# Where three engines do the side work of a feed-forward block: GpSimd's halves of the weights, the residual scaling and the closing norm's sums of squares

## The chip, the cores and the metric

The kernel runs on one core of a Trainium2 chip. A core has five engines that run side by side and meet only at semaphores: TensorE (PE in the profile, its weight loads PEld), VectorE (DVE), ScalarE (ACT), GpSimd (POOL) and SyncE (SP, which here only starts transfers). The metric is the device time of one execution in microseconds (us).

## What is computed

One layer of a streaming encoder over 1024 prompt frames and 32 sample frames (T = 1056 columns in all): an attention and mLSTM sub-layer, and then the channel sub-layer, which is all that the change touches. Cut to it:

```python
def conv_ffn(h, conv_buf, w_up, b_up, conv_w, conv_b, w_down):
    u = h @ w_up + b_up
    ctx = jnp.concatenate([conv_buf.astype(u.dtype), u], axis=1)
    uc = conv_b + sum(conv_w[j] * ctx[:, j:j + T] for j in range(CONV_W))
    a, g = jnp.split(uc, 2, axis=-1)
    return (a * jax.nn.gelu(g)) @ w_down, ctx[:, T:]
...
    x = layer_norm(ALPHA * x + g1 * (merged @ prm['w_out']), prm['ln1_w'], prm['ln1_b'])
    h = x * (1 + sc2) + sh2
    f, conv_new = conv_ffn(h, conv_buf, prm['w_up'], prm['b_up'], prm['conv_w'], prm['conv_b'], prm['w_down'])
    x = layer_norm(ALPHA * x + g2 * f, prm['ln2_w'], prm['ln2_b'])
```

D_MODEL is 1024, D_FF is 2816, so `w_up` has 44 blocks of 128 output channels, an `a` block and a `g` block for each of 22 pairs.

## The kernel before

**Precision.** Every product is made of three matmuls of rounded halves (high by high, high by low, low by high). So each weight must be split before TensorE can use it: a CAST that rounds it (the high half, line 508) and a TENSOR_TENSOR that subtracts (the low half, line 510). Both are GpSimd's work, in `round_unit`; weights arrive by DMA in `w_raw`, two panels deep.

**The feed-forward block.** The first three pairs (pi = 0 to 2) are plain products in six panels (`SINGLES`), split by `split`. From pi = 3 (`PAIR0`) on, `up_pair` forms a pair by a Strassen-Winograd scheme in seven terms, A11, S2, S1, S3, A12, A22, S4 (for pi = 3 in the order A11, S2, A12, S3, S1, A22, S4), 24 matmuls of 264 columns each. S1 to S4 are sums of weight quarters, each formed from the last, so GpSimd makes A11, S1, S2, S3, A12, A22, S4 strictly in that order: for an S a sum (line 518), a CAST and a subtraction. For A12 and A22 ScalarE does the CAST's work (`plain_high`, line 1371), and GpSimd only subtracts once `a_hi` says so. Units of half a panel lie in five slots of `w_unit`; a unit waits (`unit_free`) until the unit five places before it has been read. After each two pairs, TensorE multiplies by two panels of `w_down` (`down`, 24 tiles of 6 matmuls, line 935), and DVE adds each tile to the residual `x_c` (`down_take`, line 2011). The residual was scaled by DVE before (`residual_scale`, line 1922, eight instructions in four calls).

**ScalarE beside it** runs one hand-written order: for a pair it copies the A11 term (`first_take`, 1364), takes the finished x banks after A12 (`x_take`, 1377), does the convolution's first tap (`up_tap`, 1391), gelu (1396) and rounding (`ffn_round`, 1406). Ahead of pi = 3 the same queue makes the inputs of the scheme (`h2_full`, `sums_high`, `t1_high`) and takes the banks of the six plain panels (`up_take`, 1356).

**The closing norm** goes by three column ranges n = 0, 1, 2 of 352 columns and eight rows m of 128 channels. For each (m, n): DVE takes the tile, GpSimd adds it to a running sum (line 591), ScalarE squares it (1319) into one of two slots, DVE adds the square to a second running sum (`ln_add_square`, 1859) one step later. When both sums of a range are whole, TensorE averages them over the channels (`ln_means`, 863 and 866), which stands in its queue behind the first three tiles of the next range; from n = 1 on DVE also normalises the range before, two instructions of 704 columns for each of m = 3 to 6 (`ln_pair`, 1877 and 1879).

Nothing is reordered by a scheduler: each engine runs what the source says in that order.

## Time and profile before

| | us |
|---|---|
| median of 3 runs | 1894.92 |
| lowest, highest | 1891.34, 1895.84 |
| the profiled execution, whole | 1895.71 |
| its span in the trace | 1893.9 |
| TensorE busy | 1813.9 (96%) |
| VectorE busy | 1130.8 (60%) |
| GpSimd busy | 862.4 (46%) |
| ScalarE busy | 608.7 (32%) |
| granted TensorE clock, mean | 0.981 |

A row of a timeline has the start, the length, engine, line, operation and what was written from what; the bracket behind it is the idle time of the engine just before, and who ended it. A wait row has who waited for whom, the sum, how often and the longest. The feed-forward block begins at about 1100 us of the span, its pairs run from 1207 to 1803 us, the closing norm from about 1820 us to the end.

### The profile page before, as it was taken

What the parts mean: (1) busy time and instruction counts of PE and PEld (TensorE: products, weight loads), DVE (VectorE), ACT (ScalarE), POOL (GpSimd) and SP (SyncE); (2) the same over time, 40 slices, a digit from 0 to 9 for tenths busy, and PEclk for the clock granted to TensorE, in tenths of its full rate; (3) what the DMA queues carried; (4) which work ended last, traced back from release to release, by engine and by line L of the source; (5) the groups of instructions that cost most, each with busy time, mean ns of one, the idle gap of its engine ahead of it and who ended that gap; (6) DMA issues with size and microseconds to landing.
All of it is one profiled execution on the core that took longest, in us unless ns stands there. A gap on an engine that the chain in (4) does not pass through costs nothing.

```text
span 1893.9 us, 30909 instructions
## 1 busy us (share of the span) xinstructions
PE 1813.9 (96%) x12255; PEld 1737.0 (92%) x12255; DVE 1130.8 (60%) x2002; ACT 608.7 (32%) x1375; POOL 862.4 (46%) x605
## 2 busy tenths in 40 slices
PE   7999999999999999999999996889999999999984
PEld 6999888888999999899999996889999999999983
DVE  4837875773322324364345869675676668666687
ACT  3213444433222323342111685122222222322345
POOL 0332212212222222133336357297778778877851
PEclk9999999999999999999999998899999999999997
DMA  9443321114334334265333001011111111101112
GB/s 389 167 145 107 120 85 69 57 57 136 97 107 125 123 107 121 84 230 182 125 125 102 12 12 49 23 46 45 45 46 68 39 53 45 68 23 68 45 34 83
DMA packets 78903, 173.44 MB, mean 92 GB/s; under 512 B 9300, under 2 KB 42452, under 8 KB 78632
## 3 DMA queue, kind: packets, MB, share of 16 engines
q1 hardware_dynamic: 55112, 119.63, 18.8%
q10 hardware_dynamic: 23648, 51.84, 7.7%
q8 instruction: 97, 1.59, 0.4%
q14 instruction: 46, 0.38, 0.1%
HBM read 139.21 MB, written 32.24 MB: 91 GB/s over the span
## 4 chain that ended last, share of the span: by engine, by line
PE 84%; DVE 6%; POOL 2%; ACT 2%; DMA 2%; DVEq 2%; issue 2%; ACTq 0%; SPq 0%; POOLq 0%
PE acc L607 37%; PE px L889 12%; PE acc L889 7%; PE px L935 6%; PE acc L935 4%; PE px L854 2%; PE px L678 1%; PE acc L854 1%; PE px L878 1%; PE px L707 1%; PE px L690 1%; PE px L704 1%; PE px L780 1%; PE px L779 1%; PE px L778 1%
## 5 line engine op out<-in xcount | busy, mean ns | idle before, releaser
L607 PE MATMUL acc<-x_hilo_a,w_hilo 128*128 128x352 f32 x4032 | 664.3, 324 | 2.6 <-ACT x_c L1037 1.7
L607 PEld LDWEIGHTS acc<-x_hilo_a,w_hilo 128*128 128x128 f32 x4032 | 643.1, 188 | 10.8 <-issue 10.0
L485 POOL CAST w_hilo<-w_raw 128x1024 fp32r<-128x1024 f32 x73 | 84.8, 1162 | 732.7 <-PE acc L607 624.8
L510 POOL TENSOR_TENSOR w_unit<-w_raw,w_unit 128x512 fp32r<-128x512 f32 x116 | 171.5, 1478 | 70.6 <-ACT w_unit L1371 61.7
L487 POOL TENSOR_TENSOR w_hilo<-w_raw,w_hilo 128x1024 fp32r<-128x1024 f32 x73 | 189.0, 2589 | 5.8
L935 PE MATMUL px<-ffn_act,w_unit 128*128 128x352 f32 x900 | 152.0, 324 | 0.6 <-issue 0.5
L935 PEld LDWEIGHTS px<-ffn_act,w_unit 128*128 128x128 f32 x900 | 145.6, 189 | 1.6 <-issue 1.4
L889 PE MATMUL px<-x_hilo_a,w_unit 128*128 128x264 f32 x1128 | 145.2, 284 | 0.2 <-POOL w_unit L510 0.2
L1774 DVE SCALAR_TENSOR_TENSOR c_state<-c_state,stage,px 128x257 f32<-128x257 f32 x36 | 17.4, 482 | 206.9 <-PE px L780 206.9
L889 PEld LDWEIGHTS px<-x_hilo_a,w_unit 128*128 128x128 f32 x1128 | 140.5, 188 | 0.3 <-issue 0.3
L889 PE MATMUL px<-h_sums,w_unit 128*128 128x264 f32 x828 | 109.2, 287 | 3.5 <-POOL w_unit L510 3.5
L889 PEld LDWEIGHTS px<-h_sums,w_unit 128*128 128x128 f32 x828 | 105.1, 191 | 3.7 <-issue 3.7
L935 PE MATMUL acc<-ffn_act,w_unit 128*128 128x352 f32 x540 | 96.2, 332 | 9.3 <-issue 7.2
L1094 ACT ACTIVATE stage<-acc 128x352 f32<-128x352 f32 x123 | 55.3, 455 | 152.4 <-PE acc L607 148.0
L935 PEld LDWEIGHTS acc<-ffn_act,w_unit 128*128 128x128 f32 x540 | 90.3, 195 | 11.1 <-issue 9.0
L889 PE MATMUL acc<-x_hilo_a,w_unit 128*128 128x264 f32 x696 | 92.6, 289 | 5.8 <-POOL w_unit L510 5.8
L1079 ACT ACTIVATE probs<-probs,neg_max 128x192 f32<-128x192 f32 (+3 forms) x136 | 58.8, 433 | 121.5 <-DVE exp_sink L1647 121.5
L2011 DVE SCALAR_TENSOR_TENSOR x_c<-px,mod,x_c 128x352 f32<-128x352 f32 (+1 forms) x201 | 88.0, 482 | 11.8 <-PE px L935 11.1
L889 PEld LDWEIGHTS acc<-x_hilo_a,w_unit 128*128 128x128 f32 x696 | 89.4, 193 | 5.9 <-ACT u_row_g L1364 5.9
L1597 DVE CUSTOM_DVE_ANT_0 stage<-adaT_ring,silu_bc 128x1024 f32<-128x1024 f32 x64 | 87.0, 1396 | 2.4 <-issue 1.9
L510 POOL TENSOR_TENSOR w_unit<-w_sum,w_unit 128x512 fp32r<-128x512 f32 x57 | 83.6, 1467 | 4.6
L508 POOL CAST w_unit<-w_raw 128x512 fp32r<-128x512 f32 x78 | 73.3, 940 | 26.0 <-issue 11.1
(319 smaller groups left out, 3037.4 us busy)
## 6 DMA issues: line engine op xcount, KB each, us to landing
w_raw<-in_w_panels SPq DMA_DIRECT2D x141, 512.0 KB, 3.3
z_spill<-stage ACTq DMA_DIRECT2D x41, 528.0 KB, 2.7
adaT_ring<-in_w_adaT SPq DMA_DIRECT2D x32, 512.0 KB, 4.5
stage<-z_spill ACTq DMA_DIRECT2D x20, 528.0 KB, 4.8
ada_ring<-in_w_ada SPq DMA_DIRECT2D x16, 512.0 KB, 13.3
zc<-z_spill SPq DMA_DIRECT2D x8, 1024.0 KB, 9.8
x_c<-in_x SPq DMA_DIRECT2D x8, 528.0 KB, 14.9
x_c<-in_x ACTq DMA_DIRECT2D x8, 528.0 KB, 4.0
```

The lines of the kernel that those rows point to most:

```text
L485: nc.gpsimd.tensor_copy(to[:, 0, :], raw[:, s, :]).then_inc(w_hi, 1)
L487: nc.gpsimd.tensor_tensor(to[:, 1, :], raw[:, s, :], to[:, 0, :].bitcast(F32), ALU.subtract).then_inc(w_ready, 1)
L508: nc.gpsimd.tensor_copy(to[:, 0, :], src).then_inc(w_hi, 1)
L510: nc.gpsimd.tensor_tensor(to[:, 1, :], src, to[:, 0, :].bitcast(F32), ALU.subtract).then_inc(w_ready, 1)
L607: last = mm(acc[:, n, 0:NW], whl[:, slot, wi, k * P:(k + 1) * P], rhs[:, xi, k, n * NW:(n + 1) * NW], start=(k == 0 and j == 0), stop=(k = ...
L854: last = mm(to, w[:, wi, k * P:(k + 1) * P], XA[:, xi, k, n * NW:(n + 1) * NW], start=(k == 0 and j == 0), stop=(k == KT - 1 and j == 2))
L889: last = mm(to, w[:, wi, k * P:(k + 1) * P], x[:, xi, k, q * QN:(q + 1) * QN], start=(start and k == 0 and i == 0), stop=(k == KH - 1 and ...
L935: done = mm(to, w[:, wi, col:col + P], act[:, xi, k, n * NW:(n + 1) * NW], start=(first and k == 0 and q == 0), stop=(last and k == 1 and ...
L1079: A(pb[0:R, hh, j, 0:w], pb[0:R, hh, j, 0:w], ACT.Exp, bias=nmx[0:R, hh, j:j + 1], accum_out=rsum[0:R, hh, j:j + 1])
L1094: A(ST[:, slot, n * NW:(n + 1) * NW], acc[:, n, 0:NW], ACT.Copy).then_inc(acc_free[n], 1)
L1597: V.tensor_tensor_reduce(ST[:, 2 + s, 0:D], adaT[:, i, :], sbc[:, s, :], 1.0, 0.0, ALU.mult, ALU.add, ast[:, i, s:s + 1])
L2011: last = V.scalar_tensor_tensor(XC[:, m, a:b], src[:, a - n * NW:b - n * NW], mod[:, 5, m, s:s + 1], XC[:, m, a:b], ALU.mult, ALU.add)
```

## The change

Five edits, all in the feed-forward block and the norm behind it:

1. `UNIT_PREV`, a table: a unit takes the slot of the one held unit that TensorE reads first, not of the one five places before. Most units keep their predecessor; S4 follows S2 where it followed S1, the next pair's A11 follows S1 (for pi = 4, A12) where it followed S2.
2. ScalarE makes the high half of A11 as well, for every pair but the first; GpSimd's CAST of it goes. For an even pi (and 21) it stands in ScalarE's queue right behind `x_take` of the pair before, for an odd pi behind gelu.
3. The residual is scaled by ScalarE, eight instructions at three places, and DVE's eight go; each row's first take waits for it (`xc_rdy`).
4. ScalarE takes the banks of the plain panels earlier: `up_take(1, 2)` ahead of `h2_full(2)`, `up_tap(0, 1)` and `up_take(2, n)` ahead of `h2_full(3)`; and A12's high half of pi = 3 goes ahead of `t1_high(2)`.
5. In the closing norm GpSimd adds the squares too: the square of row m - 1 right behind the sum of row m. DVE's 19 additions go.

```diff
+def unit_places():
+    reads = [(item, part) for item in ITEMS[NSING:] for part in (terms(2 * item[1] + item[2]) if item[0] == "p" else (0, 1))]
+    slot, prev, held = {}, {}, {}
+    for r, unit in enumerate(UNIT_RING):
+        if r < NUNIT:
+            slot[unit], prev[unit] = r, None
+        else:
+            prev[unit] = min(held.values(), key=reads.index)
+            slot[unit] = slot[prev[unit]]
+        held[slot[unit]] = unit
+    return slot, prev
...
+        def plain_parts(pi):
+            return ("A12", "A22") if pi == PAIR0 else ("A11", "A12", "A22")
...
-                if unit[1] in ("A12", "A22"):
-                    pool.wait_ge(a_hi, 2 * (2 * unit[0][1] + unit[0][2] - PAIR0) + (1 if unit[1] == "A12" else 2))
+                pi = 2 * unit[0][1] + unit[0][2]
+                if unit[1] in plain_parts(pi):
+                    pool.wait_ge(a_hi, high_of(pi, unit[1]))
...
+            def add_square(m, n):
+                cols = slice(n * NW, (n + 1) * NW)
+                count = (KT - 1) * (NT + n) + m - 1
+                pool.wait_ge(ln_sq, rank(1, m, n) + 1)
+                pool.wait_ge(sq_used, count)
+                nc.gpsimd.tensor_tensor(lsum2[:, 1, cols], lsum2[:, 1, cols], sqslot(count), ALU.add).then_inc(sq_used, 1)
...
+                    if m > 1:
+                        add_square(m - 1, n)
+                add_square(KT - 3 if n == NT - 1 else KT - 1, n)
...
+            def residual_scale(k):
+                A(XC[:, k, :], XC[:, k, :], ACT.Identity, scale=der[:, 4, k:k + 1], bias=der[:, 5, k:k + 1]).then_inc(xc_rdy, 1)
...
-            h2_full(2)
             up_take(1, 2)
-            h2_full(3)
+            h2_full(2)
             up_tap(0, 1)
-            sums_high(2)
-            sums_high(3)
             for n in range(NT):
                 up_take(2, n)
+            h2_full(3)
+            sums_high(2)
             up_tap(1, 0)
+            sums_high(3)
             ffn_gelu(0)
...
             up_tap(1, 1)
+            for k in range(3):
+                residual_scale(k)
...
             ffn_gelu(1)
+            residual_scale(3)
             ffn_round(1)
...
-            for kt in range(KH):
-                t1_high(kt)
-                if kt == 1:
-                    ffn_gelu(2)
+            for k in range(4, KT):
+                residual_scale(k)
+            t1_high(0)
+            t1_high(1)
+            ffn_gelu(2)
+            plain_high(PAIR0, "A12")
+            t1_high(2)
+            t1_high(3)
             act.wait_ge(fc_in, 32)
             for pi in range(PAIR0, 2 * FF):
+                after_down = pi % 2 and PAIR0 < pi < 2 * FF - 2
                 if pi > PAIR0:
+                    if not after_down:
+                        plain_high(pi, "A11")
                     up_tap(pi - 1, 1)
                     up_tap(pi - 1, 0)
-                if pi % 2 and PAIR0 < pi < 2 * FF - 2:
+                if after_down:
                     ffn_gelu(pi - 1)
-                plain_high(pi, "A12")
+                    plain_high(pi, "A11")
+                if pi > PAIR0:
+                    plain_high(pi, "A12")
                 first_take(pi)
                 plain_high(pi, "A22")
...
             def down_row(j, m):
+                if j == 0:
+                    dve.wait_ge(xc_rdy, m + 1)
```

What stands in a row on the engines where the prediction looks. ScalarE between pair 5 and pair 6, before (`stage<-px` is `x_take` of pair 5, `conv_out` and `stage` its `up_tap`):

```order
L1377 ACTIVATE stage<-px,ffn_consts 128x264 [waits bk_ready4]
L1377 ACTIVATE stage<-px,ffn_consts 128x264 [waits bk_ready5]
L1385 ACTIVATE conv_out<-u_row_g 128x2 [waits bk_free7]
L1386 ACTIVATE conv_out<-u_row_g 128x2
L1391 ACTIVATE stage<-u_row_g,ffn_consts 128x1058 [waits pr_rdy]
```

and in the changed kernel:

```order
L1411 ACTIVATE stage<-px,ffn_consts 128x264 [waits bk_ready4]
L1411 ACTIVATE stage<-px,ffn_consts 128x264 [waits bk_ready5]
L1405 ACTIVATE w_unit<-w_raw 128x512 [waits term_rdy,raw_in1]
L1419 ACTIVATE conv_out<-u_row_g 128x2 [waits bk_free7]
L1420 ACTIVATE conv_out<-u_row_g 128x2
L1425 ACTIVATE stage<-u_row_g,ffn_consts 128x1058 [waits pr_rdy]
```

The A11 half of pair 6 (`w_unit<-w_raw`) now stands behind both takes of pair 5. GpSimd at the same place, from the low half of pair 5's S4 to the low half of pair 6's S2, before:

```order
L510 TENSOR_TENSOR w_unit<-w_sum,w_unit 128x512 [waits w_hi]
L508 CAST w_unit<-w_raw 128x512 [waits term_rdy,raw_in1,w_ready]
L510 TENSOR_TENSOR w_unit<-w_raw,w_unit 128x512 [waits w_hi]
L518 TENSOR_TENSOR w_sum<-w_raw 128x512 [waits raw_in0,w_ready]
L508 CAST w_unit<-w_sum 128x512 [waits term_rdy,w_sum]
L510 TENSOR_TENSOR w_unit<-w_sum,w_unit 128x512 [waits w_hi]
L518 TENSOR_TENSOR w_sum<-w_sum,w_raw 128x512 [waits w_ready]
L508 CAST w_unit<-w_sum 128x512 [waits bk_ready5,w_sum]
L510 TENSOR_TENSOR w_unit<-w_sum,w_unit 128x512 [waits w_hi]
```

and in the changed kernel:

```order
L534 TENSOR_TENSOR w_unit<-w_sum,w_unit 128x512 [waits w_hi]
L534 TENSOR_TENSOR w_unit<-w_raw,w_unit 128x512 [waits a_hi,term_rdy,w_ready,raw_in1]
L542 TENSOR_TENSOR w_sum<-w_raw 128x512 [waits raw_in0,w_ready]
L532 CAST w_unit<-w_sum 128x512 [waits term_rdy,w_sum]
L534 TENSOR_TENSOR w_unit<-w_sum,w_unit 128x512 [waits w_hi]
L542 TENSOR_TENSOR w_sum<-w_sum,w_raw 128x512 [waits w_ready]
L532 CAST w_unit<-w_sum 128x512 [waits bk_ready5,w_sum]
L534 TENSOR_TENSOR w_unit<-w_sum,w_unit 128x512 [waits w_hi]
```

One CAST has gone, and the first instruction of the pair waits for `a_hi`, ScalarE's word. GpSimd in the closing norm's first range, where before stood one sum and `x6` of the next:

```order
L591 TENSOR_TENSOR ln_sums_last<-x_c 128x352 [waits w_ready,r_rdy]
L591 TENSOR_TENSOR ln_sums_last<-ln_sums_last,x_c 128x352 [waits s1_add,r_rdy] x6
L591 TENSOR_TENSOR ln_sums_last<-x_c 128x352 [waits r_rdy]
L591 TENSOR_TENSOR ln_sums_last<-ln_sums_last,x_c 128x352 [waits s1_add,r_rdy] x6
L591 TENSOR_TENSOR ln_sums_last<-x_c 128x352 [waits r_rdy]
```

and in the changed kernel, the end of that range and the start of the next:

```order
L622 TENSOR_TENSOR ln_sums_last<-ln_sums_last,x_c 128x352 [waits s1_add,r_rdy]
L614 TENSOR_TENSOR ln_sums_last<-ln_sums_last,stage 128x352 [waits sq_used,ln_sq]
L622 TENSOR_TENSOR ln_sums_last<-ln_sums_last,x_c 128x352 [waits s1_add,r_rdy]
L614 TENSOR_TENSOR ln_sums_last<-ln_sums_last,stage 128x352 [waits sq_used,ln_sq] x2
L622 TENSOR_TENSOR ln_sums_last<-x_c 128x352 [waits r_rdy]
```

Sums and squares alternate: 14 instructions for each of the first two ranges where 7 were, 10 for the last where 5 were.

## Rows read from the trace of the kernel before

**Rows 1.** The page, part 1: busy us, share, instructions.

```profile
PE 1813.9 (96%) x12255; PEld 1737.0 (92%) x12255; DVE 1130.8 (60%) x2002; ACT 608.7 (32%) x1375; POOL 862.4 (46%) x605
```

**Rows 2.** Waits of PE: who, for whom, us in total, times, longest.

```profile
PE acc L889 <- POOL w_unit L510: 10.3, 2, 5.8
PE acc L878 <- ACT stage L1356: 9.8, 1, 9.8
PE acc L935 <- issue: 7.2, 1, 7.2
PE px L863 <- POOL ln_sums_last L591: 6.9, 2, 3.9
PE px L889 <- POOL w_unit L510: 3.6, 2, 3.5
PE px L1000 <- POOL ln_sums_last L591: 2.6, 1, 2.6
```

**Rows 3.** Timeline of PE, 1120 to 1300 us.

```profile
1181.37 5.62 PE L935 MATMUL acc<-ffn_act,w_unit 128*128 128x352 f32 x18 [7.18 <-issue]
...
1218.94 5.62 PE L889 MATMUL acc<-x_hilo_a,w_unit 128*128 128x264 f32 x24 [5.75 <-POOL w_unit L510]
```

**Rows 4.** Timeline of POOL, the last two panels split.

```profile
1138.29 2.70 POOL L487 TENSOR_TENSOR w_hilo<-w_raw,w_hilo 128x1024 fp32r<-128x1024 f32 x1
...
1154.83 2.73 POOL L487 TENSOR_TENSOR w_hilo<-w_raw,w_hilo 128x1024 fp32r<-128x1024 f32 x1
```

**Rows 5.** Groups by line, 1050 us on: busy us, mean ns.

```profile
L1922 DVE TENSOR_SCALAR x_c<-x_c,der 128x1056 f32<-128x1056 f32 x8 | 10.6, 1369 | 0.0
```

**Rows 6.** Timeline of ACT, `first_take` of pair 3.

```profile
1217.26 0.65 ACT L1364 ACTIVATE u_row_g<-acc 128x264 f32<-128x264 f32 x2
```

**Rows 7.** Timeline of POOL, 1299 to 1314 us: pair 6's units.

```profile
1299.27 1.29 POOL L510 TENSOR_TENSOR w_unit<-w_raw,w_unit 128x512 fp32r<-128x512 f32 x1
...
1306.98 1.29 POOL L510 TENSOR_TENSOR w_unit<-w_sum,w_unit 128x512 fp32r<-128x512 f32 x1
...
1309.70 1.53 POOL L508 CAST w_unit<-w_raw 128x512 fp32r<-128x512 f32 x1
1311.30 2.19 POOL L510 TENSOR_TENSOR w_unit<-w_raw,w_unit 128x512 fp32r<-128x512 f32 x1
```

**Rows 8.** Timeline of ACT, 1300 to 1311 us.

```profile
1302.37 0.48 ACT L1377 ACTIVATE stage<-px,ffn_consts 128x264 f32<-128x264 f32 x1 [0.99 <-PE px L889]
...
1310.26 0.61 ACT L1371 ACTIVATE w_unit<-w_raw 128x512 fp32r<-128x512 f32 x1
```

**Rows 9.** Timeline of PE, pair 6's S2.

```profile
1310.91 3.09 PE L889 MATMUL px<-h_sums,w_unit 128*128 128x264 f32 x24
```

**Rows 10.** Timeline of DVE, pair 5's convolution.

```profile
1308.72 2.03 DVE L1945 SCALAR_TENSOR_TENSOR stage<-u_row_g,ffn_consts,stage 128x1058 f32<-128x1058 f32 x1
```

**Rows 11.** Windows: length, busy of PE, PEld, DVE, ACT, POOL, PEclk, DMA, GB/s.

```profile
1822.00:1824.00 2.00, 1.85 (x11) 1.85 (x12) 1.59 (x4) 1.38 (x3) 0.94 (x1) 1.00 0.13 39
...
1833.00:1834.00 1.00, 1.00 (x5) 1.00 (x4) 0.32 (x2) 0.90 (x4) 0.95 (x1) 0.50 0.00 0
...
1870.00:1871.00 1.00, 0.80 (x2) 0.50 (x2) 1.00 (x2) 0.06 (x1) 0.05 (x1) 0.51 0.41 155
```

**Rows 12.** Tile `ln_sums_last`, 1820 to 1875 us: ns min/median/max, first and last start.

```profile
L1859 DVE TENSOR_TENSOR ln_sums_last<-ln_sums_last,stage x19: 526/586/1322, 1823.7 to 1873.0; 128x352 f32<-128x352 f32 x19
L591 POOL TENSOR_TENSOR ln_sums_last<-ln_sums_last,x_c x16: 924/988/1107, 1824.0 to 1869.1; 128x352 f32<-128x352 f32 x16
```

**Rows 13.** Timeline of POOL, six running sums of range 0.

```profile
1824.03 6.94 POOL L591 TENSOR_TENSOR ln_sums_last<-ln_sums_last,x_c 128x352 f32<-128x352 f32 x6
```

**Rows 14.** Timeline of DVE, the takes of rows 4 and 5 of range 1.

```profile
1840.37 0.58 DVE L2011 SCALAR_TENSOR_TENSOR x_c<-acc,mod,x_c 128x352 f32<-128x352 f32 x1
...
1844.09 0.58 DVE L2011 SCALAR_TENSOR_TENSOR x_c<-acc,mod,x_c 128x352 f32<-128x352 f32 x1
```

More of the change, by code:

```diff
@@ L95, with terms @@
 UNIT_RING = [unit for unit in UNITS if unit[0][0] == "p" or unit[0][1] < FF - 1]
-UNIT_SLOT = {unit: r % NUNIT for r, unit in enumerate(UNIT_RING)}
+def terms(pi):
+    return ("A11", "S2", "A12", "S3", "S1", "A22", "S4") if pi == PAIR0 else ("A11", "S2", "S1", "S3", "A12", "A22", "S4")
+def unit_places():
[9 more added lines that the diff above has]
+    return slot, prev
+UNIT_SLOT, UNIT_PREV = unit_places()
 def bank_fills():
@@ L331, in build @@
         term_rdy, s1_rd, part_rd, w_sum = (sem(n) for n in ("term_rdy", "s1_rd", "part_rd", "w_sum"))
-        a_hi = sem("a_hi")
+        a_hi, xc_rdy = sem("a_hi"), sem("xc_rdy")
         hf_rdy, ts_rdy, ts_hi, ts_lo, t34_lo = (sem(n) for n in ("hf_rdy", "ts_rdy", "ts_hi", "ts_lo", "t34_lo"))
@@ L353, in freed @@
             return bk_free[b], r + 1
-        def terms(pi):
-            return ("A11", "S2", "A12", "S3", "S1", "A22", "S4") if pi == PAIR0 else ("A11", "S2", "S1", "S3", "A12", "A22", "S4")
         def seen(pi, q):
@@ L365, in part_of, with high_of @@
             return 6 * (pi - PAIR0) + 2 * ("U2", "U3", "C22").index(part) + q + 1
+        def plain_parts(pi):
+            return ("A12", "A22") if pi == PAIR0 else ("A11", "A12", "A22")
+        def high_of(pi, part):
+            return sum(len(plain_parts(x)) for x in range(PAIR0, pi)) + plain_parts(pi).index(part) + 1
         def row_made(pi, r):
@@ L370, in unit_free @@
         def unit_free(eng, unit):
-            r = UNIT_RING.index(unit)
-            if r < NUNIT:
-                eng.wait_ge(*ready(("u", *SINGLES[3 + r // 2], NT - 1)))
+            if UNIT_PREV[unit] is None:
+                eng.wait_ge(*ready(("u", *SINGLES[3 + UNIT_SLOT[unit] // 2], NT - 1)))
                 return
-            item, part = UNIT_RING[r - NUNIT]
+            item, part = UNIT_PREV[unit]
             if item[0] == "d":
@@ L1370, in plain_high @@
                 unit_free(act, (item, part))
-                A(wu[:, UNIT_SLOT[item, part], 0, :], raw[:, p % 2, HALF:D], ACT.Copy).then_inc(a_hi, 1)
+                A(wu[:, UNIT_SLOT[item, part], 0, :], raw[:, p % 2, 0:HALF] if part == "A11" else raw[:, p % 2, HALF:D], ACT.Copy).then_inc(a_hi, 1)
             def x_take(pi):
@@ L1472, in _ @@
             sums_high(1)
+            up_take(1, 2)
             h2_full(2)
-            up_take(1, 2)
-            h2_full(3)
             up_tap(0, 1)
-            sums_high(2)
-            sums_high(3)
             for n in range(NT):
                 up_take(2, n)
+            h2_full(3)
+            sums_high(2)
             up_tap(1, 0)
+            sums_high(3)
             ffn_gelu(0)
@@ L1918, in sums_full @@
                 V.tensor_tensor(h2[:, 0:HN], h2[:, 0:HN], h2[:, HN:T], ALU.subtract).then_inc(ts_rdy, 1)
-            def residual_scale(kt):
-                for k in (kt, kt + KH):
-                    V.tensor_scalar(XC[:, k, :], XC[:, k, :], der[:, 4, k:k + 1], der[:, 5, k:k + 1], ALU.mult, ALU.add)
             def t2_low(kt):
@@ L2050, in _ @@
             t2_low(3)
-            residual_scale(0)
             ffn_conv(1, 0)
             ffn_prod(0)
-            residual_scale(1)
             ffn_conv(1, 1)
@@ L2057, in _ @@
             ffn_prod(1)
-            residual_scale(2)
             ffn_conv(2, 0)
             ffn_low(1)
-            residual_scale(3)
             dve.drain()
@@ L2132, in _ @@
                         ln_pair(n - 1, KT - 2)
-                    elif m > 1:
-                        ln_add_square(1, m - 1, n)
-                    elif n and m == 0:
-                        ln_add_square(1, KT - 1, n - 1)
                     if n and m == 2:
```

## The prediction, made before the changed kernel was run

> **What bounds the kernel now.** The page first: TensorE is busy for 1813.9 us of 1893.9 [rows 1], so a change can only give back a part of the 80 us in which it stands still, and anything that makes it wait costs its full length. The list of its waits says where it stands still [rows 2]; the reader is to look at the longest ones and at who ended them. Three lie ahead of the pairs' steady run: 9.8 us for a bank that ScalarE takes late, 7.2 us ahead of the first down tile, and two waits for GpSimd, 5.8 and 4.5 us (10.3 together), in pairs 3 and 4. One of 3.5 us stands in the last pair, and those for `ln_sums_last` in the closing norm. Between 1265 and 1780 us there is none: 17 pairs in which TensorE never waits. So the second thing to read is not a wait but a slack: how early each unit is ready there before TensorE asks.
>
> Behind a long wait the granted clock falls from 2.4 to 1.2 GHz: after 5.75 us of waiting 24 matmuls took 5.62 us [rows 3], where they take 3.09 [rows 9]. It fell after waits of 3.0 us (the shorter of the two in 6.9) and of 2.6 us: 0.50 and 0.51 [rows 2, 11]. It did not fall behind the 1.8 us wait that ended at 1822.15 us: 1.00 [rows 11].
>
> **The change, part by part.** All terms are set against the profiled execution (1895.71 us, 1.8 of it outside the span, 0.8 above the median of the three runs).
>
> *Ahead of the pairs.* With `up_take(2, n)` ahead of `h2_full(3)` the bank is free in time and the 9.8 us wait goes. What is late next is the weights: panel 4's split ends at 1138.29 + 2.70 = 1140.99, panel 5's at 1154.83 + 2.73 = 1157.56 [rows 4], and both hang on `sums_high` results that come no earlier than now. TensorE reaches panel 4 at 1139.4 (waits 1.8 us), panel 5 at 1152.9, and waits there some 5 us until 1158, with the clock low again. So the last plain panel ends near 1172 where it ended at 1174.2. Then TensorE waits for DVE's first activations, until 1181.37 [rows 3]. DVE loses eight scalings of 1.37 us, 10.6 in all [rows 5], six of which stand ahead of that point (about 8 us). But its chain now waits for ScalarE, which has got them: gelu, tap and rounding follow one another, with three scalings (some 3.5 us) ahead of the first rounding and one ahead of the second. Following that chain step by step I get 1179. **Term A: -2.4 us**; the bounds are 0 (the chain is as long as now) and -5 (GpSimd collides less with DVE).
>
> *Pair 3.* A12's high half comes 9 us earlier, so its low half no longer holds TensorE. Next in line is `first_take`: TensorE may not add to the x bank before ScalarE has copied it, and ScalarE still does that only behind `t1_high(3)`. It did so at 1217.26 [rows 6]; half a microsecond earlier now, so the term starts at about 1217.15 where it started at 1218.94 [rows 3]. **Term B: -1.8 us**, clock low as before; bounds 0 and -8.3 (the whole 5.75 us and the 2.5 us of low clock).
>
> *Pair 4.* Its S2 came 4.5 us late because pair 3's S4 waited for the slot of S1. S4 now takes the slot of S2, read far earlier, and GpSimd is some 3 us ahead when TensorE asks. The wait and the low clock behind it go (4.5 + 2.1). **Term C: -6.6 us**; 0 if the slot was not what held it.
>
> *The steady pairs.* This is the part that the change leaves least alone. For an even pair ScalarE makes A11's high half behind `x_take` of the pair before, and that waits for the fifth of its seven terms. Pair 6: the second take runs from 1302.37 to 1302.85, then the half takes 0.61 us [rows 8], so GpSimd starts A11's low half at about 1303.4. It started at 1299.27 [rows 7]. GpSimd idles meanwhile, since its order is fixed. From there S1 and S2 need a sum, a CAST and a subtraction each: 1.29 + 0.61 + 1.29 with gaps of 0.08, so 3.4 us a unit, 6.8 for both, and with A11's own 1.3 S2 is ready at 1311.5. It was ready at 1306.98 + 1.29 = 1308.27, and TensorE asked at 1310.91 [rows 7, 9]: 2.6 us of slack become 0.6 us of lateness, 0.8 with the signal. That is the lower bound. But at 1308.72 DVE starts pair 5's convolution [rows 10], two instructions that read SBUF twice, and GpSimd and DVE take turns there. The rows show what it costs GpSimd at just this place: the CAST and the subtraction that ran there took 1.53 and 2.19 us [rows 7]. In the changed kernel S2's CAST and subtraction stand at this place, which makes S2 ready at 1313.4 and the wait 2.6 us. I take 2.6, since it is the same DVE work at the same time. The first such row after a 2.6 us wait shows the low clock, one after 1.8 us does not [rows 2, 11]; a fall costs 1.6 to 2 us. I take 1.2 as the mean over falls and no falls. Eight pairs have this form (6, 8, ..., 20). **Term D: 8 x (2.6 + 1.2) = +30.4 us**; bounds 8 x 0.8 = 6.4 and 8 x 4.6 = 36.8. The odd pairs (5 to 19) have their A11 late too, behind gelu, but GpSimd then has the 24 down tiles to catch up: no cost.
>
> *The last pair* (21) has the same form and no slack: it waits 3.5 us now [rows 2], and A11's low half starts 1 us later and collides with two more DVE instructions. **Term E: +1.9 us** (0 to +4).
>
> *Steps at no cost.* The 19 halves of 0.61 us on ScalarE (32% busy) stand where it idles 8 us before a take; `xc_rdy` is long reached when a down tile is taken. If either cover were gone, each would cost its own length once.
>
> *The closing norm.* In range 0 GpSimd ran seven sums from 1822.94 to 1824.03 + 6.94 = 1830.97 [rows 13], and TensorE waited for the last of them (3.0 us). Now it runs 14 instructions of 0.94 us with 0.08 between them, 14.3 us, to 1837.2: **+6.3 us**. DVE's takes are quicker without the additions but cannot help: TensorE's queue holds the means ahead of row 3 of the next range. From row 3 on DVE sets the pace, 1844.09 - 1840.37 = 3.72 us a row [rows 14]: a take, an addition that waited for GpSimd's sum (1322 ns where 526 is its least) and the two normalising instructions of 0.89. Now GpSimd has two instructions a row against DVE's two, and they exclude each other: 0.7 for the take, then 0.94, 0.75, 0.87, 0.75 in turn, 4.0 us: +0.3 for each of six rows, **+1.8 us** (bounds 0 and +4.5, if GpSimd runs both of its own first). At the head of the two ranges the shift instruction falls behind a GpSimd one: **+0.9 us**. **Term F: +9.0 us** (5.5 to 12).
>
> A rule against this part: the Trainium skill (GPSIMD Engine Reference, Engine selection) calls GpSimd about twice as slow as VectorE for elementwise work on two inputs and advises VectorE. The trace agrees: 988 ns against DVE's least of 526 [rows 12]. The Trainium skill (SBUF — State Buffer, Who interferes with whom) says that a VectorE instruction with two SBUF inputs and a GpSimd one that reads SBUF exclude each other for the whole instruction. The 1322 ns of [rows 12] are such a case; by that rule D has its contended price.
>
> **The sum.** -2.4 - 1.8 - 6.6 + 30.4 + 1.9 + 9.0 = +30.5 us on 1895.7, so 1926.
>
> **The rivals.**
>
> *Shorter waits, no low clock.* The collision at 1308.72 falls out otherwise, so that a wait is 0.8 to 1.7 us and the clock stays: D is 6.4 to 13.6. With F at 7 to 9: -10.8 + 13 + 1.5 + 8, about +12: 1908. For it speaks that 1.8 us left the clock alone; against it the CAST and subtraction of [rows 7].
>
> *Faster.* The place is again A11 of the even pairs: GpSimd makes up its 4 us before S2 is asked for, as it could if S1 and S2 ran faster than in the rows. D and E are 0, the gains ahead reach their far ends (-5 - 8.3 - 6.6 = -19.9) and F its near one (+5.5): -14.4, so 1881. With the gains as forecast D decides by itself: -10.8 + 1.9 + 9.0 is 0, so every wait in the even pairs makes the kernel slower. Against it: even undisturbed rows give a lateness of 0.6 us.
>
> *The slot table does nothing.* Pair 4's wait stays, since pair 3's S4 or pair 4's A11 is held by something else (the panel's transfer): +6.6, so 1933.
>
> *Worse.* A wait in S2 also brings one in S3 or in the down tiles, or the norm's rows fall to 4.4 us: D + F is 15 more: 1941.
>
> **How the numbers follow.** Forecast (D between 20 and 37): 0.62, the time 1926. Shorter waits: 0.19, about 1908, a quarter of it within 0.3%. Faster: 0.06. Slot table: 0.06. Worse: 0.07. The range reaches from the middle of the shorter waits to the upper bounds of D and F together: -10.8 + 12 + 1 + 6.5 = +8.7 below, -9 + 37 + 3 + 12 = +43 above: 1904 to 1938. A measurement of this kernel tells about 0.3% (5.7 us) from no change. Faster by more: 0.05; within: 0.06; slower by more: 0.89.
>
> **What would show it.** In the list of waits, those for L1356 gone (A), `acc L889 <- POOL` at 1218 by ScalarE's copy and shorter (B), none at 1244 (C). In the steady stretch, eight waits of S2 for GpSimd's subtraction, 2 to 3 us each, at every even pair, and the clock at 0.50 behind most (D); GpSimd idle for 6 to 7 us ahead of each of those A11, ended by ScalarE's `w_unit`. In the norm, a wait of about 9 us for `ln_sums_last` at the first means, and rows of about 4.0 us (F). The forecast is wrong if S2 of the even pairs is on time.

## The result, and the profile after

The changed kernel took 1922.2 us (median of 4 runs, 1920.12 to 1924.28) against 1894.33 for the kernel before: 1.5% longer, ratio 1.0149 with a 95% interval of 1.0132 to 1.0167. The prediction was 1926, range 1904 to 1938. The profiled execution took 1920.12 us, its span is 1918.1; the one of before had 1893.9. So the two traces are 24.2 us apart, and the medians 27.9: all that is read off traces below adds up to the 24.2, and the rest lies in how single executions scatter.

The waits of PE in the changed kernel (engine, line, for whom: us in total, times, longest), to be held against [rows 2]:

```profile
PE px L923 <- POOL w_unit L534: 15.4, 5, 4.9
PE acc L923 <- POOL w_unit L534: 10.5, 4, 2.6
PE px L897 <- POOL ln_sums_last L622: 10.4, 2, 5.9
PE acc L969 <- issue: 6.8, 1, 6.8
...
PE px L912 <- POOL w_hilo L510: 5.5, 1, 5.5
PE acc L923 <- ACT u_row_g L1398: 4.0, 1, 4.0
```

The 9.8 us for ScalarE's bank have gone. Nine waits for GpSimd's `w_unit` stand there, 25.9 us in all, where four of 13.9 us stood before. The timeline of PE says where they lie (start, length, what; in brackets the wait just before):

```profile
1177.55 5.23 PE L969 MATMUL acc<-ffn_act,w_unit 128*128 128x352 f32 x18 [6.81 <-issue]
...
1212.76 4.71 PE L923 MATMUL acc<-x_hilo_a,w_unit 128*128 128x264 f32 x24 [4.04 <-ACT u_row_g L1398]
...
1298.79 4.46 PE L923 MATMUL px<-h_sums,w_unit 128*128 128x264 f32 x24 [2.62 <-POOL w_unit L534]
...
1366.76 4.58 PE L923 MATMUL acc<-h_sums,w_unit 128*128 128x264 f32 x24 [2.62 <-POOL w_unit L534]
...
1434.85 4.68 PE L923 MATMUL px<-h_sums,w_unit 128*128 128x264 f32 x24 [2.62 <-POOL w_unit L534]
...
1775.81 4.68 PE L923 MATMUL acc<-h_sums,w_unit 128*128 128x264 f32 x24 [2.62 <-POOL w_unit L534]
...
1802.86 4.95 PE L923 MATMUL px<-h_sums,w_unit 128*128 128x264 f32 x24 [4.88 <-POOL w_unit L534]
```

There are eight rows with 2.62 us between 1298 and 1776, one for each even pair, and always at S2; the 24 matmuls behind take 4.46 to 4.70 us where [rows 9] has 3.09. At the even pairs GpSimd and ScalarE do this (timelines of POOL and of ACT, pair 6):

```profile
1288.76 1.29 POOL L534 TENSOR_TENSOR w_unit<-w_raw,w_unit 128x512 fp32r<-128x512 f32 x1 [6.99 <-ACT w_unit L1405]
1290.13 1.29 POOL L542 TENSOR_TENSOR w_sum<-w_raw 128x512 f32<-128x512 f32 x1
...
1294.89 1.52 POOL L532 CAST w_unit<-w_sum 128x512 fp32r<-128x512 f32 x1
1296.49 2.16 POOL L534 TENSOR_TENSOR w_unit<-w_sum,w_unit 128x512 fp32r<-128x512 f32 x1
```

```profile
1287.47 0.48 ACT L1411 ACTIVATE stage<-px,ffn_consts 128x264 f32<-128x264 f32 x1 [0.99 <-PE px L923]
1287.84 0.62 ACT L1405 ACTIVATE w_unit<-w_raw 128x512 fp32r<-128x512 f32 x1
```

ScalarE's half stands right behind the second take, GpSimd idles 6.99 us for it, and S2's CAST and subtraction take 1.52 and 2.16 us. [rows 7] had 1.53 and 2.19 for the two instructions that stood beside the same convolution.

Read by stretches, from the starts of PE's blocks in the two timelines, the spans differ as follows. The stretch ends are the first plain panel (before 1096.98, after 1095.69), the first down tile (1181.37, 1177.55), pair 3 (1207.18, 1202.71), the down tiles behind pair 4 (1264.50, 1249.62), those behind pair 18 (1713.46, 1726.71), the last down block (1803.01, 1822.21) and the end.

| stretch | term | predicted | measured |
|---|---|---|---|
| ahead of the block | none | 0 | -1.3 |
| plain panels, first down tiles | A | -2.4 | -3.2 |
| pairs 3 and 4 | B + C | -8.4 | -10.4 |
| seven even pairs, to the tiles behind pair 18 | D, 7 of 8 | +26.6 | +28.1 |
| pairs 19 to 21 | D, the eighth, and E | +5.7 | +6.0 |
| from the last down block to the end | F | +9.0 | +5.0 |
| sum | | +30.5 | +24.2 |

### The profile page after: what moved, and what is told of

Its sections match the earlier page's. It is cut to its first block, busy times and chain, and to the rows that moved or that the text cites. A ratio compares the mean times of both kernels' runs of the same rounds, so it can differ in the third digit from the quotient of the medians.

```text
span 1918.1 us, 30973 instructions
## 1 busy us (share of the span) xinstructions
PE 1820.7 (95%) x12255; PEld 1742.5 (91%) x12255; DVE 1110.0 (58%) x1975; ACT 626.6 (33%) x1401; POOL 867.5 (45%) x606
## 4 chain that ended last, share of the span: by engine, by line
PE 81%; POOL 6%; DVE 5%; issue 3%; ACT 2%; DVEq 1%; DMA 1%; ACTq 0%; SPq 0%; POOLq 0%
PE acc L641 37%; PE px L923 10%; PE acc L923 7%; PE px L969 6%; PE acc L969 4%; POOL w_unit L534 2%; PE px L888 2%; PE px L712 1%; POOL w_sum L542 1%; PE acc L888 1%; POOL w_unit L532 1%; PE px L741 1%; PE px L724 1%; PE px L738 1%; PE px L814 1%
## 5 line engine op out<-in xcount | busy, mean ns | idle before, releaser
L534 POOL TENSOR_TENSOR w_unit<-w_raw,w_unit 128x512 fp32r<-128x512 f32 x116 | 166.1, 1432 | 146.8 <-ACT w_unit L1405 137.9
L923 PE MATMUL px<-h_sums,w_unit 128*128 128x264 f32 x828 | 115.7, 297 | 15.4 <-POOL w_unit L534 15.4
L923 PEld LDWEIGHTS px<-h_sums,w_unit 128*128 128x128 f32 x828 | 111.2, 202 | 16.3 <-issue 16.3
L2056 DVE SCALAR_TENSOR_TENSOR x_c<-px,mod,x_c 128x352 f32<-128x352 f32 (+1 forms) x201 | 88.3, 482 | 13.9 <-PE px L969 12.0
L534 POOL TENSOR_TENSOR w_unit<-w_sum,w_unit 128x512 fp32r<-128x512 f32 x57 | 89.4, 1569 | 4.6
L923 PE MATMUL acc<-h_sums,w_unit 128*128 128x264 f32 x540 | 76.9, 300 | 10.5 <-POOL w_unit L534 10.5
```

Of the source, the lines that this page charges most:

```text
L534: nc.gpsimd.tensor_tensor(to[:, 1, :], src, to[:, 0, :].bitcast(F32), ALU.subtract).then_inc(w_ready, 1)
L923: last = mm(to, w[:, wi, k * P:(k + 1) * P], x[:, xi, k, q * QN:(q + 1) * QN], start=(start and k == 0 and i == 0), stop=(k == KH - 1 and ...
L2056: last = V.scalar_tensor_tensor(XC[:, m, a:b], src[:, a - n * NW:b - n * NW], mod[:, 5, m, s:s + 1], XC[:, m, a:b], ALU.mult, ALU.add)
```

## The experiments

Line numbers of a row are those of its own kernel. Ratios are to the kernel before, as measured beside each.

### A11's high half back on GpSimd

```diff
-            return ("A12", "A22") if pi == PAIR0 else ("A11", "A12", "A22")
+            return ("A12", "A22")
...
-                    if not after_down:
-                        plain_high(pi, "A11")
...
                     ffn_gelu(pi - 1)
-                    plain_high(pi, "A11")
```

> The changed kernel with edit 2 alone undone: GpSimd rounds A11's high half again, as before, with the new slots. My theory (the eight waits of 2.62 us come from A11's high half standing behind x_take): GpSimd starts A11's low half of pair 6 about 11.9 us after the pair before it began, as in the kernel before (11.7), the eight waits and the low clock behind them go (8 x 4.0 = 32) and the last pair gives back 1.9: 1922.2 - 34 = 1888. Rival 1 (the new slots hold the even pairs' units): the waits stay, 1922. Rival 2 (the waits went only to be replaced by others at S3 or in the down tiles): 1900 or more.

1885.65 us, ratio 0.9957 (0.9943 to 0.9972). All eight waits have gone, and the kernel is faster than before. Rival 1 and rival 2 fall: the new slots hold nothing, and no other wait took the place. The last pair waits 2.76 us.

### A11's high half on ScalarE, but ahead of `x_take`

```diff
-                    if not after_down:
-                        plain_high(pi, "A11")
...
+                if pi % 2 or pi == 2 * FF - 2:
+                    if pi < 2 * FF - 1:
+                        plain_high(pi + 1, "A11")
                 x_take(pi)
```

> The changed kernel with A11's high half still on ScalarE, but for the even pairs and the last one ahead of x_take of the pair before instead of behind it. My theory (the place in ScalarE's queue is the whole cause, not who does the rounding): the half is made as soon as the panel has landed, 11 to 12 us after the pair before began, x_take (13.3 us) isn't delayed, GpSimd is on time: 1887 to 1889, like the kernel with the half on GpSimd. Rival (ScalarE is the wrong engine for it, since its copy brings a signal more or the panel comes late and x_take with it): waits of 1 us or more stay at S2 or come up at the x bank, 1895 to 1910.

1887.32 us, ratio 0.9963 (0.9950 to 0.9976): the same within the intervals. Timelines of ACT and POOL at pair 6:

```profile
1282.27 0.63 ACT L1405 ACTIVATE w_unit<-w_raw 128x512 fp32r<-128x512 f32 x1 [5.20 <-DMA w_raw<-in_w_panels]
```

```profile
1283.20 1.29 POOL L534 TENSOR_TENSOR w_unit<-w_raw,w_unit 128x512 fp32r<-128x512 f32 x1 [2.11 <-ACT w_unit L1405]
```

The time is the one expected, and the rival's waits didn't come; only the last pair still waits, 4.07 us. The half now waits for nothing but the panel. So the loss was not that ScalarE does the rounding but where it stands: moving one call past two short takes was worth 35 us, and no wait is left in the even pairs.

### The half between the two takes

```diff
                 for q in range(2):
+                    if q and (pi % 2 or pi == 2 * FF - 2) and pi < 2 * FF - 1:
+                        plain_high(pi + 1, "A11")
                     act.wait_ge(*ready(("x", pi, q)))
...
-                    if not after_down:
-                        plain_high(pi, "A11")
```

> The changed kernel with A11's high half of the even pairs and of the last between the two copies of x_take instead of behind them: 1.37 us earlier, not more (at about 1286.5 of the changed kernel's span where it ran at 1287.84). My theory (the price of lateness isn't proportional: at 1.4 us less, S2's CAST is done before DVE's convolution begins and only its subtraction collides, so it ends near 1296.1 where TensorE asks at 1296.17): the eight waits shrink from 2.62 to 0.5 us or less at the full clock, the last pair by about 2: 1887 to 1892. Rival (each microsecond of lateness costs one of waiting): eight waits of 1.25 us, the clock not lowered, 1900.

1890.94 us, ratio 0.9983 (0.9974 to 0.9992). PE and POOL at pair 6:

```profile
1295.66 3.15 PE L923 MATMUL px<-h_sums,w_unit 128*128 128x264 f32 x24 [0.26 <-POOL w_unit L534]
```

```profile
1292.64 0.61 POOL L532 CAST w_unit<-w_sum 128x512 fp32r<-128x512 f32 x1
1293.33 2.18 POOL L534 TENSOR_TENSOR w_unit<-w_sum,w_unit 128x512 fp32r<-128x512 f32 x1
```

The CAST was done before the convolution began and took 0.61 us; the subtraction collided as before. GpSimd began A11's low half 14.6 us after pair 5 did, where it was 16.1 in the changed kernel. So 1.5 us less lateness took 2.36 us of wait away in each of eight pairs, and the low clock with it. The rival, a microsecond for a microsecond, falls. The last pair kept its wait (4.71 us), against my expectation of some 2 us less.

### DVE's convolution cut short

```diff
+            def short_conv(pi, r):
+                row = ST[:, conv_row(pi, r), 0:32]
+                dve.wait_ge(cv_a, row_made(pi, r))
+                V.scalar_tensor_tensor(row, ub[r][:, 0:32], consts(pi, r)[:, 1:2], row, ALU.mult, ALU.add)
+                dve.drain()
+                V.scalar_tensor_tensor(row, ub[r][:, 1:33], consts(pi, r)[:, 2:3], row, ALU.mult, ALU.add).then_inc(cv_d, 1)
...
                 else:
-                    ffn_conv(pi - 1, 1)
+                    short_conv(pi - 1, 1)
```

> The changed kernel with DVE's first convolution of every odd pair from 3 on, and of pair 20, cut to 32 columns of 1058 (the rest of that row's two taps is left out), so that nothing of length runs on DVE while GpSimd forms S2's halves of the even pair. Nothing else moves. My theory (1.8 of the 2.62 us are the collision of GpSimd's CAST and subtraction with that convolution, 0.8 is lateness without it, and the clock doesn't fall behind 0.8): eight waits of 0.8 us at the full clock, 8 x (2.62 + 1.55 - 0.82) = 26.8 less, the last pair 1.8 less: 1893 to 1895. Rival (GpSimd is slow there for another reason, or the lateness is all in the start): eight waits of 2 us or more, 1915 to 1922.

1897.41 us, ratio 1.0019 (1.0010 to 1.0029). PE and POOL at pair 6:

```profile
1299.95 3.16 PE L923 MATMUL px<-h_sums,w_unit 128*128 128x264 f32 x24 [0.82 <-POOL w_unit L534]
```

```profile
1297.84 0.61 POOL L532 CAST w_unit<-w_sum 128x512 fp32r<-128x512 f32 x1
1298.53 1.27 POOL L534 TENSOR_TENSOR w_unit<-w_sum,w_unit 128x512 fp32r<-128x512 f32 x1
```

Eight waits of 0.82 or 0.83 us stand where 2.62 stood, at the full clock. That splits what a pair pays: 0.8 us of lateness, 1.8 of collision with DVE's convolution, 1.4 to 1.6 of low clock. The CAST and the subtraction take 0.61 and 1.27 us alone and 1.52 and 2.16 beside the convolution: the two engines meet here with no semaphore between them. The Trainium skill (SBUF — State Buffer, Who interferes with whom) has such a pair of instructions exclude each other for the whole of one; the run agrees, each of GpSimd's two loses 0.9 us. The whole is some 3 us above what was expected. The seven periods of two pairs up to pair 18 took 456.4 us where the changed kernel took 477.1, 3.0 us a pair and not 3.35, for the most part because each block of down tiles starts 0.24 us later again behind its last term, as it did in the kernel before; the profiled execution also has 1.3 us more ahead of the block and 1.3 more in the norm.

### The slot table alone

The kernel before with edit 1 only (its diff is that of the change).

> The kernel before with edit 1 alone, the table of slots. My theory (S4 of pair 3 waited for the slot of S1, and that was the 4.5 us wait of pair 4): the wait of 4.53 us at S2 of pair 4 goes with the low clock behind it, 6.6 us less: 1894.3 - 6.6 = 1887.7; nothing in the steady pairs, where the panel's landing sets A11's start. Rival (the wait in pair 4 was the lateness of pair 3's A12, which edit 4 takes away): it stays, 1894.

1884.32 us, ratio 0.9952 (0.9937 to 0.9967). Of PE's waits these stand in pairs 3 and 21, and none in pair 4:

```profile
1217.71 5.62 PE L906 MATMUL acc<-x_hilo_a,w_unit 128*128 128x264 f32 x24 [5.76 <-POOL w_unit L527]
...
1773.00 4.69 PE L906 MATMUL px<-h_sums,w_unit 128*128 128x264 f32 x24 [3.18 <-POOL w_unit L527]
```

From pair 3 to the down tiles behind pair 4 it took 49.5 us where the kernel before took 57.3, so the table alone is worth 7.8 us there, and the rival falls. Unlooked for, the seven periods of two pairs and their down tiles up to pair 18 took 447.4 us where 449.0 stood. The timelines of PE say where: in the kernel before, each block of down tiles starts some 1.7 or 3.1 us behind the start of the last row of the pair, here in five of seven cases 1.45 or 2.90, 0.24 us sooner. No row names what held it. The result, 1884.32, is 3.4 us below what was expected. It also stands against 1885.65 for the changed kernel with edit 2 undone: edits 3, 4 and 5 together bring nothing on top of the table, since what A and B give back goes in the closing norm.

### The residual scaled by DVE

```diff
-            for k in range(3):
-                residual_scale(k)
...
-            residual_scale(3)
...
-            for k in range(4, KT):
-                residual_scale(k)
...
-                if j == 0:
-                    dve.wait_ge(xc_rdy, m + 1)
...
+            vector_scale(0)
             ffn_conv(1, 0)
             ffn_prod(0)
+            vector_scale(1)
             ffn_conv(1, 1)
             ffn_low(0)
             ffn_prod(1)
+            vector_scale(2)
             ffn_conv(2, 0)
             ffn_low(1)
+            vector_scale(3)
```

> The changed kernel with edit 3 alone undone: DVE scales the residual again. My theory (freeing the bank early brings nothing by itself, since the last activations come from DVE's chain, which the scalings lengthen): the first down tile begins about 3 us later again, +3.2: 1925.4. Rival (edit 4 brought the gain, the scalings lie beside it): 1922.

1925.37 us, ratio 1.0172 (1.0157 to 1.0187). PE at the first down tile:

```profile
1181.18 5.62 PE L969 MATMUL acc<-ffn_act,w_unit 128*128 128x352 f32 x18 [9.58 <-issue]
```

It begins at 1181.18, 0.2 us from [rows 3], although the 9.8 us wait for the bank is gone. The wait only moved: 4.85 us stand at the split of panel 5, and 9.58 us in front of this tile where 7.18 stood. So edit 4 alone gives nothing here, and edit 3 on top of it gives the whole gain: 3.2 us by the medians, as expected, with intervals that just overlap, and 2.9 us at this tile, counted from the first plain panel. Whether edit 3 would give it without edit 4 wasn't run.

### `first_take` of pair 3 earlier

```diff
             plain_high(PAIR0, "A12")
+            act.wait_ge(fc_in, 32)
+            first_take(PAIR0)
             t1_high(2)
             t1_high(3)
-            act.wait_ge(fc_in, 32)
...
-                first_take(pi)
+                if pi > PAIR0:
+                    first_take(pi)
```

> The changed kernel with first_take of pair 3 ahead of t1_high(2) and t1_high(3) in ScalarE's queue. My theory (with edit 4 the wait at A12 of pair 3 is for that copy alone): the wait of 4.04 us goes, and the low clock behind it (4.71 us for a row that takes 3.06): 5.7 us less, 1916.5. Rival (the copies of t1 are late in turn, DVE's t1_low(3) ends near 1214 where TensorE would ask at 1214.5): a wait of 1 to 3 us comes up at S1 of pair 3, 1918 to 1920.

1921.45 us, ratio 1.0150 (1.0135 to 1.0166): no change. PE, ACT and POOL, pairs 3 and 4:

```profile
1208.81 3.08 PE L923 MATMUL acc<-x_hilo_a,w_unit 128*128 128x264 f32 x24
...
1230.34 4.64 PE L923 MATMUL acc<-h_sums,w_unit 128*128 128x264 f32 x24 [3.19 <-POOL w_unit L534]
```

```profile
1219.37 0.63 ACT L1405 ACTIVATE w_unit<-w_raw 128x512 fp32r<-128x512 f32 x1 [4.40 <-DMA w_raw<-in_w_panels]
```

```profile
1225.07 2.19 POOL L542 TENSOR_TENSOR w_sum<-w_sum,w_raw 128x512 f32<-128x512 f32 x1
1227.32 1.53 POOL L532 CAST w_unit<-w_sum 128x512 fp32r<-128x512 f32 x1
```

A12 runs without a wait at the full clock, as I said, and 3.19 us at the low clock have come up at S2 of pair 4. The rival had roughly the size of the wait and not the place: pair 4's first half waited for its panel, which can be fetched only when GpSimd has formed the sum for S4 of pair 3 (the half starts 3.4 us behind the end of that sum, here as in the changed kernel), and that stood behind A22's half, which was still behind `t1_high(3)`. TensorE ahead of time only met the panel sooner. The panel isn't all of the 3.19 us: S2's sum and CAST take 2.19 and 1.53 us beside DVE's convolution of pair 3, 1.8 us more than alone, so this wait has the same collision in it as those of the even pairs.

### The squares back on DVE, in all ranges and in range 0

```diff
-                    if m > 1:
-                        add_square(m - 1, n)
-                add_square(KT - 3 if n == NT - 1 else KT - 1, n)
...
+                    elif m > 1:
+                        ln_add_square(1, m - 1, n)
+                    elif n and m == 0:
+                        ln_add_square(1, KT - 1, n - 1)
```

> The changed kernel with edit 5 alone undone: DVE adds the squares again. From the two traces, the stretch from the first down tile of the last block to the end grew from 90.9 to 95.9 us. My theory: that is edit 5 and nothing else, so the kernel takes 5.0 us less: 1917.2. Rival (part of those 5 us comes from the last pair's later end, or from the clock in the state in which the block before left it): 1919 to 1921.

1918.51 us, ratio 1.0133 (1.0118 to 1.0148). By the medians that is 3.7 us less than the changed kernel, with intervals that overlap, and 1918.5 lies between the theory and the rival; the stretch from the last down block to the end is clear: 90.8 us, against 95.9 with the edit and 90.9 before. For range 0 alone:

```diff
-                    if m > 1:
+                    if n and m > 1:
                         add_square(m - 1, n)
-                add_square(KT - 3 if n == NT - 1 else KT - 1, n)
+                if n:
+                    add_square(KT - 3 if n == NT - 1 else KT - 1, n)
...
+                    elif n == 0 and m > 1:
+                        ln_add_square(1, m - 1, n)
+                    elif n == 1 and m == 0:
+                        ln_add_square(1, KT - 1, n - 1)
```

> The changed kernel with the squares of range 0 alone back on DVE; ranges 1 and 2 stay with GpSimd. In the traces the price lies ahead of the first means: from the first down tile of the last block to row 3 of range 1 it grew by 4.7 us, from there to the last sum it shrank by 0.3, and the end took 0.6 more. My theory (range 0 is dense, every tile finished ahead of GpSimd's sums, and there a second instruction a row is pure length, while in ranges 1 and 2 it falls into GpSimd's idle time): nearly all comes back, 1917 to 1918. Rival (by my prediction's own terms, 2.7 of 9 us were in the rows and heads of ranges 1 and 2, so 3 tenths of the price stays): 1919.

1918.52 us, ratio 1.0142 (1.0125 to 1.0158). By medians the two can't be told apart. In the traces the stretch takes 92.1 us here: 3.8 of the 5.1 us come back with range 0, 1.3 stay with ranges 1 and 2. That is nearer to the rival's three tenths than to my "nearly all". PE at the first means (2.96 us of wait, as in [rows 2], where the changed kernel has 5.90) and at the second:

```profile
1851.72 0.83 PE L898 MATMUL px<-ln_sums_last,ones 128*128 128x352 f32 x2 [2.96 <-POOL ln_sums_last L622]
...
1874.55 1.51 PE L898 MATMUL px<-ln_sums_last,ones 128*128 128x352 f32 x2 [4.56 <-POOL ln_sums_last L622]
```

### Everything put right

The changed kernel with the squares on DVE, and in pair 3 both `first_take` and A22's high half ahead of `t1_high(2)`; once with A11's half on ScalarE ahead of `x_take`, once with it on GpSimd.

```diff
             plain_high(PAIR0, "A12")
+            act.wait_ge(fc_in, 32)
+            first_take(PAIR0)
+            plain_high(PAIR0, "A22")
             t1_high(2)
             t1_high(3)
...
```

> The changed kernel with three things put right: A11's high half of the even pairs ahead of x_take, the squares on DVE, and for pair 3 first_take and A22's high half ahead of t1_high(2), so that GpSimd frees the panels for pair 4 early. My theory (in the last experiment the wait moved to pair 4 because its panel landed at 1219.4, held back by A22 of pair 3): no wait in pairs 3 to 20, the terms add: 1887.3 - 5.1 - 5.7 = 1876.5, faster than the kernel before by 0.9%. Rival (pair 4's S2 waits again, since DVE's convolution collides with GpSimd there whatever the panel does): a wait of 2 to 3 us at the low clock stays, 1881.

> As the run with everything put right, but with A11's high half on GpSimd again for all pairs. My theory (with either engine the half is made as soon as the panel lands): within 2 us of its twin, 1875 to 1878. Rival (ScalarE's copy saves GpSimd's 0.61 us where GpSimd is late, in pairs 4 and 21, or costs a signal more): a difference of 2 to 4 us either way, seen at S2 of pair 21.

1879.4 us, ratio 0.9923 (0.9910 to 0.9935), and 1876.07 us, ratio 0.9905 (0.9892 to 0.9919). Both beat the kernel before, by 0.8 and 1.0%, and the changed one. The second is where it was expected, the first 2.9 us above. PE and DVE in the second:

```profile
1215.61 1.70 PE L920 MATMUL acc<-h_sums,w_unit 128*128 128x264 f32 x12 [3.00 <-issue]
...
1765.11 3.18 PE L920 MATMUL px<-h_sums,w_unit 128*128 128x264 f32 x24 [2.66 <-POOL w_unit L534]
```

```profile
1214.46 0.71 DVE L1978 TENSOR_TENSOR stage<-stage,x_hilo_a 128x528 f32<-128x528 f32 x1
1215.09 0.42 DVE L2014 TENSOR_TENSOR u_part<-acc,u_row_g 128x264 f32<-128x264 f32 x1
```

Pair 4 is free of waits in both, its panel having landed 3.4 us behind a sum that ends 5.6 us sooner in the pair (the second run), so the reading of the panel was right. But a wait of 3.0 us has come up at S3 of pair 3, in neither expectation. PE starts 0.1 us behind DVE's first read of S2's bank (L2014, done at 1215.51), for which the source makes S3 wait, and that read stands behind the last `t1_full`, two of whose instructions, and the `t1_low` ahead of it, now collide with GpSimd's earlier units (1.11, 1.61 and 1.00 us where the changed kernel has 0.70 to 0.71). No run moves that read. The two kernels differ in pairs 19 to 21: 67.1 us against 64.2. ScalarE's half of A11 stands there behind a rounding that waits for DVE until 1755.8, and the wait at S2 of pair 21 is 4.08 us at the low clock; with GpSimd it is the 2.66 above, at the full clock.

## Why the prediction was right, and where it was off

**What bounds it, and the sign: right.** The nearly equal columns of the table hide one choice on which all rests, D. That 1926 came within 4 us of 1922.2 is in part luck: by the traces the terms add up to 24.2 us and not 30.5, with F 4.0 us too dear, the gains of B and C together 2.0 too small and D 1.5 too cheap, and the medians happen to lie 3.7 us further apart than the traces.

**Term D: right in cause, place and parts.** The step "that waits for the fifth of its seven terms" and the 0.8 + 1.8 us built from [rows 7, 10] gave 2.6; measured 2.62, eight times. Both parts were tested one by one: without the convolution 0.82 stays, and with the half 1.5 us earlier 0.26. The last choice was a mean of 1.2 us for the clock; it fell behind every one of the eight waits and cost 1.4 to 1.6, so the choice was 0.2 to 0.4 us too low. It shows as only 0.2 us a pair (4.0 measured, 3.8 predicted), since the 4.0 is a net figure: in PE's timeline a wait and the row behind it push the rest back by 4.3 us, and against that each block of down tiles starts 0.24 us sooner behind its last term than in the kernel before (1.45 and 2.90 us where it was about 1.69 and 3.14). I had no such gain in D. The start of GpSimd was put at 1303.4 in the time of the kernel before; in pairs counted from their own start that is 15.8 us (1303.4 - 1287.56), measured 16.1.

**Term E: right.** The wait is 4.88 us where 3.48 stood, and the row behind it 4.95 where 4.68 stood: 1.7 us, predicted 1.9.

**Term A: right in what is late next, a little small.** The two waits at the splits of panels 4 and 5 came (1.48 and 5.46 us, predicted 1.8 and about 5). The gain at the first tile is 2.5 us when the -1.3 ahead of the block is taken out, and the row behind has 0.4 us less of low clock. The run with DVE's scalings gives the cause: with edit 4 in place, all of it is edit 3.

**Terms B and C: the place and the waits right, the clock left out.** B's wait shrank by 1.7 (predicted 1.8), but the low clock behind it took 4.71 us for the row instead of 5.62, where I wrote "clock low as before". C was 7.8 with the table alone, not 6.6; beside the wait and its clock the 0.47 us ahead of the down tiles and the 0.16 of pair 3 went too ([rows 3] doesn't show them). The far bound of B, -8.3, was out of reach with edit 4 as it is: with `first_take` out of the way, pair 4's S2 was 3.2 us late, by its panel and the collision.

**Term F: the step that failed.** The mechanism stands: GpSimd's 14 instructions hold the means, and DVE's rows got longer. But I wrote "14.3 us, to 1837.2: +6.3". The timeline of POOL, range 0:

```profile
1842.14 0.95 POOL L622 TENSOR_TENSOR ln_sums_last<-x_c 128x352 f32<-128x352 f32 x1 [8.62 <-DVEq L2060]
1843.23 0.94 POOL L622 TENSOR_TENSOR ln_sums_last<-ln_sums_last,x_c 128x352 f32<-128x352 f32 x1
1844.14 0.95 POOL L614 TENSOR_TENSOR ln_sums_last<-ln_sums_last,stage 128x352 f32<-128x352 f32 x1
1845.05 0.94 POOL L622 TENSOR_TENSOR ln_sums_last<-ln_sums_last,x_c 128x352 f32<-128x352 f32 x1
...
1852.17 0.93 POOL L622 TENSOR_TENSOR ln_sums_last<-ln_sums_last,x_c 128x352 f32<-128x352 f32 x1
1853.06 1.99 POOL L614 TENSOR_TENSOR ln_sums_last<-ln_sums_last,stage 128x352 f32<-128x352 f32 x2
```

One instruction follows another after 0.90 us, not 1.02: alternate sums don't depend on each other, and the 0.08 us gap that I added, read from dependent instructions, isn't there. So the 14 took 12.9 us, not 14.3. From 1842.14 the last sum ends after 11.0 us where it ended after 8.0, so the first of the two means starts 2.9 us later, the second 4.2; row 3 of the next range starts 4.7 us later, not 6.3. From there to the last sum the changed kernel is 0.3 us quicker: the rows take 3.88 us (the takes at 1863.82 and 1867.70), not 4.0, and the heads lost nothing although the shift did fall behind a GpSimd instruction (0.85 us for 0.51). 0.6 us came at the end. 5.0 in all, just below my lower bound of 5.5, and the wait at the first means is 5.90 us where I wrote about 9. The 5.0 is the price in this trace, not a constant: without the waits of the even pairs the stretch from the last down block to the end takes 97.3 us with edit 5 (A11 on GpSimd) against 90.4 in the last run, which has the squares on DVE, and 96.3 (ahead of `x_take`) against 90.6. That is 6.9 and 5.8 us, inside my bounds; what makes the difference isn't shown.

**The rivals.** The shorter waits without the low clock are what two edits to the changed kernel make of it, 1891 and 1897. "Faster" needed S2 on time, and with it the kernel is faster (1885.65): the point from which I said the sign is decided was the right one. The slot table did its work.

## What to carry to other kernels

Where one engine's queue is in strict order, a short step handed to another engine costs by what it stands behind there, not by its length: 0.6 us of rounding behind a take that waits for TensorE cost 35 us, and ahead of that take nothing in the even pairs. Measure the slack of what follows at each repetition of the loop (here 2.6 us in the even pairs) before giving any of it away, and look at what runs beside the shifted work, since 1.5 us of lateness brought 2.4 us of waiting once it pushed an instruction into a collision. When a wait is taken away, look for the next event in the chain (the bank, the last activation, the panel), since three of the waits removed here came back in full or in part one step later.

## What the runs showed of the hardware

**The clock doesn't follow from the length of a wait.** The rows of six kernels show it. Behind a wait of 2.62 us the granted clock fell in all eight even pairs of the changed kernel, but in the run with the squares on DVE, whose pairs are untouched, it didn't fall at the first of the eight:

```profile
1300.20 3.15 PE L920 MATMUL px<-h_sums,w_unit 128*128 128x264 f32 x24 [2.62 <-POOL w_unit L534]
```

Over the five kernels that have eight such waits each, it fell in 39 of 40. It fell behind 3.18 us (the slot table alone, 1773.00) and stayed at the full 2.4 GHz behind 2.76 (A11 back on GpSimd), 2.66 (1765.11 above) and even 3.59 us (the short convolution). Windows of one microsecond in such rows, of the short convolution behind 3.59 us, and of the slot table alone behind 3.18 (length, busy of PE, PEld, DVE, ACT, POOL, then the granted clock, DMA, GB/s):

```profile
1781.00:1782.00 1.00, 1.00 (x9) 1.00 (x10) 0.00 (x0) 0.00 (x0) 1.00 (x1) 1.00 0.00 0
```

```profile
1773.20:1774.20 1.00, 1.00 (x6) 1.00 (x6) 0.00 (x0) 0.14 (x1) 1.00 (x1) 0.54 0.00 0
```

What decides between 2.5 and 3.6 us stays open. In the rows of the feed-forward block and the closing norm, the longest wait without a fall is 3.59 us, and the shortest with one 2.52 (the slot table alone, granted clock 0.50):

```profile
1859.18 1.51 PE L1017 MATMUL px<-ln_sums_last,ones 128*128 128x352 f32 x2 [2.52 <-POOL ln_sums_last L608]
```

Behind the waits of 0.8 us and the one of 1.8 at the last block's tiles it stayed high, behind those of 3.9 us and more it was low. Behind two waits of 1.3 and 1.7 us that stand close together, ahead of the feed-forward block, it fell in six of the thirteen kernels and not in the others. A fall can also come a microsecond after the restart: with A11 back on GpSimd, behind a wait of 2.68 us, the windows from 1806.98 on have 1.00, 0.61, 0.50. So a row's own length doesn't tell all; the rows named above as staying high keep 1.00 for the 8 us behind them.

**GpSimd's pitch.** Independent 128x352 additions follow each other on GpSimd after 0.90 us, while each is recorded as 0.94: its rows overlap. Two that add to the same sum do not: the two squares from 1853.06 take 1.99 us, the two sums from 1842.14 start 1.09 us apart.
